# Order and waits of four residual loads in a hybrid decoder layer

## The chip, the cores and the metric

One Trainium2 chip, one of its cores. The metric is the device time of one launch in microseconds, here the median of three runs. TensorE multiplies, VectorE, ScalarE and GpSimd do the rest of the arithmetic; SyncE (SP in the profile) only issues transfers. GpSimd and ScalarE can issue transfers too.

## What is computed

One decoder layer over 2048 positions of width 1024, in float32. A pre-norm, one input projection to q, k, v and a pooling input u; sliding-window attention of 8 query heads over 2 key heads (window 128, with sinks and a relative bias); a causal pooling mixer of four groups; then both are projected by one matrix back into the residual. A SwiGLU feed-forward part and a gated per-layer embedding follow. The lines that matter for the change:

```python
hn = rmsnorm(h, g_attn_norm[i])
z = hn @ w_in[i]                       # input projection, "z" below
a = sliding_window_sink_attention(q, k, v, attn_sinks[i], rel_bias)
m = multiscale_pool_mixer(u, w_pool[i], pool_scale[i])
h = h + jnp.concatenate([a, m], axis=-1) @ w_out[i]    # output projection, "out" below
```

## The kernel before

Each float32 operand is split into a high and a low part, and a product is three matmuls (high by high, high by low, low by high). The 2048 positions are four tiles of 512 (t = 0 to 3), held with features on the partitions. The first part of the kernel runs the sections z(0), z(1), out(0), z(2), out(1), z(3), out(2), out(3). A z section has ten weight panels, an out section eight, all numbered in one row: z(2) is panels 28 to 37, out(1) is 38 to 45 (`OUT_AT[1]` is 38), z(3) begins at 46. Each panel is taken in two halves. The semaphore `panel_used` counts the panels that TensorE has finished, so a wait for 39 means that panel 38 is used.

An out section makes its output in two halves of four panels each (e = 0 and e = 1) in the same four PSUM banks, 24 matmuls per panel (L2616 to L2618). With the fourth panel of a half, VectorE adds each finished bank to the residual rows (`add_out`, L2030 to L2032) and so frees it: TensorE opens bank b of the second half only when add b of the first half is done. For every tile but the first, `add_out` first waits until `h_landed` has counted all four residual loads of the tile.

From panel 28 on the weight panels come in both parts from a scratch tensor (`w_parts<-w_split`, two transfers of 512 KB a panel, L963), issued by GpSimd two panels ahead of their use, in order with GpSimd's arithmetic: squares added for the norms (`add_squares`, L930) and the powers of the q/k norm (`powers_qk`, L974).

SP issues the rest in an order written out by hand. In out(1) these are the chunks of x of tile 3 (`load_chunk`, L651, eight of 256 KB into a stage of four slots, read by ScalarE and VectorE for the norm of z(3)) and the residual rows of tile 1 (`load_h`, L668, four of 512 KB). `load_h(1, b)` waits for the second norm of tile 0 to be scaled and its rows to be stored, as both tiles use one buffer `h`. `load_chunk(3, 0)` waits until the scaled rows of tile 0 (L636, from the same stage) are stored; chunks 4 to 7 wait for the chunk that held their slot to be used (its low part and its square done). ScalarE takes chunk k with half 2 + k of the section, without a wait for TensorE, and VectorE makes the low part of chunk 4 ahead of the adds of banks 0 and 1, that of chunk 5 ahead of the adds of banks 2 and 3. At half 9 follow transposes of q and k of the next tile, at half 13 the transpose of the added squares.

```python
def load_h(t, b):
    ...
    sp.wait_ge(n2_done, 4 * t)
    sp.wait_ge(h1_stored, 64 * t)
    sp.dma_start(h_of(t)[:, 2 * b:2 * b + 2, :], x_pair(t, b)).then_inc(h_landed, 16)
# add_out, VectorE
dve.wait_ge(h_landed, 64 * t)
# out section, TensorE, ahead of bank b
if first and e == 1:
    pe.wait_ge(out_added, 8 * t + b + 1)
```

Of the kernel before, what the change touches and what calls it, by code (L numbers as in the profile page):

```python
# [120 lines left out]
def build(nc, x, p, w_in, w_out, g_attn, g_q, g_k, sinks, rel_bias, w_pool, pool_scale, g_ffn,  # L121
# [13 lines left out]
    with ctx:  # L135
# [329 lines left out]
        def h_of(t):  # L465
            return h_last if t == NT - 1 else h
# [11 lines left out]
        def x_pair(t, b):  # L478
            return x[t, :, 2 * b:2 * b + 2, :]
# [86 lines left out]
        def _(sp):  # L566
# [7 lines left out]
            def load_z(t, c):  # L574
                if t < 2:
                    load(Z_AT[t] + c, z_panel(t, c))
                elif t == 2 and c == 0:
                    store_parts(SPLIT_END - 2)
                    store_parts(SPLIT_END - 1)

            def load_out(t, c):
                if t == 0:
                    load(OUT_AT[t] + c, out_panel(c))
# [50 lines left out]
            def store_n2(t, b):  # L634
                sp.wait_ge(n2_done, 4 * t + b + 1)
                sp.dma_start(hnT_d[t, :, 2 * b:2 * b + 2, :], normed(t, b)).then_inc(n2_stored[b % 2], 16)  # L636
# [7 lines left out]
            def load_chunk(t, k):  # L644
                if k >= 4:
                    sp.wait_ge(nlo, 8 * t + k - 3)
                    sp.wait_ge(sq_done, 8 * NORM1[t] + k - 3)
                elif t == 3:
                    sp.wait_ge(n2_stored[0], 32)
                    sp.wait_ge(n2_stored[1], 32)  # L650
                sp.dma_start(stage[:, k % 4, :], x[t, :, k, :]).then_inc(x_landed[k % 4], 16)  # L651

            def store_h1(t):
                sp.wait_ge(out_added, 8 * t + 8)
                for b in range(NB):
                    sp.dma_start(h1_d[t, :, 2 * b:2 * b + 2, :], h_of(t)[:, 2 * b:2 * b + 2, :]).then_inc(h1_stored, 16)

            def load_h(t, b):
                if t == 3:
                    sp.wait_ge(tqk, 24)  # L660
                    sp.wait_ge(vstaged, 12)
                    sp.wait_ge(qred, 16)
                else:
                    sp.wait_ge(n2_done, 4 * t)
                    sp.wait_ge(h1_stored, 64 * t)
                if b == 0 and t > 1:
                    sp.wait_ge(h_landed, 64 * (t - 1))
                sp.dma_start(h_of(t)[:, 2 * b:2 * b + 2, :], x_pair(t, b)).then_inc(h_landed, 16)  # L668
# [180 lines left out]
            for t in range(NT - 1):  # L849
                for c in range(10):  # L850
                    load_z(t + 1, c)
                    for half in (2 * c - 2, 2 * c - 1):
                        if t and half in SCALE2_AT:
                            store_n2(t - 1, SCALE2_AT[half])
                    if t and c == 3:
                        sp.wait_ge(panel_used, Z_AT[t + 1] + 2)
                        store_h1(t - 1)
                    if t == 0 and c in (7, 8):
                        load_chunk(2, 2 * c - 14)
                        load_chunk(2, 2 * c - 13)  # L860
                    if t == 2 and c >= 9:
                        load_h(2, 0)
                for c in range(8):
                    load_out(t, c)
                    if t == 1 and c < 3:
                        if c:
                            sp.wait_ge(panel_used, OUT_AT[1] + c)
                        for k in ((0, 1), (2, 3), ())[c]:
                            load_chunk(3, k)
                        for b in ((), (0, 1), (2, 3))[c]:  # L870
                            load_h(1, b)
                    if t < 2:
                        for k in {3: (4,), 4: (5, 6), 5: (7,)}.get(c, ()):
                            load_chunk(t + 2, k)
                    if t == 2 and c < 3:
                        load_h(2, c + 1)
                    if t == 2 and 3 <= c < 7:
                        load_h(3, c - 3)
# [1686 lines left out]
        def _(pe):  # L2565
# [370 lines left out]
            def down_step_of(half, s):  # L2936
                i, k, n = s // FPAIRS, s % FPAIRS, STEPS_D * half + s
                banks = (BS0, BS1)[i % 2]
                _, a_at, w_at = down_pair(s)
                ah, al = d_hi[s % SLOTS][:, a_at, :], d_lo[s % SLOTS][:, a_at, :]  # L2940
                wh, wl = d_hi[s % SLOTS][:, w_at, :], d_lo[s % SLOTS][:, w_at, :]
                fresh = i in (FIRST, FIFTH, SECOND)
                pe.wait_ge(d_lo_done, n + 1)
                for b in range(NB):
                    if k == 0 and i == FIRST and b == 0:
                        pe.wait_ge(n2_done, 4 * NT)
                        pe.wait_ge(cu_done, 3 * FPAIRS * (half + 1) - 2)
                    elif k == 0 and i == FIFTH:
                        pe.wait_ge(hid_done, 4 * FPAIRS * (half + 1))
                    elif k == 0 and i >= 2:  # L2950
                        pe.wait_ge(down_added, 4 * (PRODUCTS * half + i - 2) + b + 1)
                    dst = bank[banks[b]][:, :]
                    cols = slice(b * P, (b + 1) * P)
                    mm(dst, wh[:, cols], ah, start=fresh and k == 0, stop=False, skip_group_check=True)  # L2954
                    mm(dst, wh[:, cols], al, start=False, stop=False, skip_group_check=True)  # L2955
                    ins = mm(dst, wl[:, cols], ah, start=False, stop=k == FPAIRS - 1, skip_group_check=True)  # L2956
                    if k == FPAIRS - 1 and b < HALF_SUMS:
                        ins.then_inc(down, 1)
                ins.then_inc(down_step, 1)
# [160 lines left out]
```

## Time and profile before

| | |
|---|---|
| median of three runs | 2022.88 us (2021.23 to 2026.4) |
| the profiled execution | 2023.94 us, its span 2022.1 us |
| TensorE busy | 1993.7 us (99%) |
| VectorE, ScalarE, GpSimd busy | 69%, 45%, 27% |
| mean DMA rate | 159 GB/s |

Times in the rows are microseconds from the span's start. TensorE's busy share is the time in which any matmul was in flight, so it hides gaps only where they are short; what it waited for is listed apart. A granted clock of 1.00 is 2.4 GHz, one of 0.50 is 1.2 GHz.

### The profile page before, as it was taken

The page shows a single profiled execution, that of the slowest core. Times are in us where ns is not written, and L with a number is a line of the kernel's source. Part 1 is how long each engine was busy: PE and PEld are TensorE (multiplying, and loading weights), DVE is VectorE, ACT ScalarE, POOL GpSimd, SP SyncE. Part 2 cuts the span into 40 slices and gives each one's busy share as a digit, 9 for nine tenths or more (in the row PEclk, how much of TensorE's full clock was granted, in tenths as well). Part 3 has the DMA queues.
Part 4 walks back from the last instruction along what each step waited for, and adds up shares of the span by engine and source line. Part 5 has one row for each costly group of instructions (what it writes and reads, how often), then busy time and mean ns, then how long its engine had stood idle before and what let it go on. Part 6 is the DMA issues. An engine that isn't in the chain of part 4 may idle for free.

```text
span 2022.1 us, 26167 instructions
## 1 busy us (share of the span) xinstructions
PE 1993.7 (99%) x9469; PEld 1649.7 (82%) x9469; DVE 1397.4 (69%) x1896; ACT 905.6 (45%) x1489; POOL 547.7 (27%) x674
## 2 busy tenths in 40 slices
PE   9999999999999999999999999999999999999998
PEld 7887877877788888888888888788888888888887
DVE  4686664667696675666788667966556556988684
ACT  5584743757533333333333454533333333334452
POOL 5454644644322343341000131300000000000333
PEclk9999999999999999999999999999999999999999
DMA  8758556573944543544916126632232237534235
GB/s 202 202 178 261 188 186 220 168 249 113 352 139 140 178 141 120 177 138 166 331 42 197 38 94 258 200 120 68 69 115 68 68 111 238 198 91 139 84 106 206
DMA packets 198944, 321.46 MB, mean 159 GB/s; under 512 B 15557, under 2 KB 117325, under 8 KB 197536
## 3 DMA queue, kind: packets, MB, share of 16 engines
q1 hardware_dynamic: 170368, 223.45, 34.7%
q0 software_dynamic: 28304, 96.34, 13.8%
q8 instruction: 75, 1.23, 0.2%
q14 instruction: 53, 0.43, 0.1%
q10 hardware_dynamic: 144, 0.00, 0.0%
HBM read 237.93 MB, written 82.19 MB: 158 GB/s over the span
## 4 chain that ended last, share of the span: by engine, by line
PE 85%; DVE 6%; issue 3%; DMA 3%; ACT 2%; POOL 1%; SPq 0%; DVEq 0%; ACTq 0%; POOLq 0%
PE bank L2917 13%; PE bank L2919 13%; PE bank L2921 13%; PE bank L2954 7%; PE bank L2955 7%; PE bank L2956 7%; PE bank L2616 2%; PE bank L2592 2%; PE bank L2618 2%; PE bank L2594 2%; PE bank L2617 2%; PE bank L3033 2%; PE bank L3032 2%; PE bank L3031 2%; PE bank L2593 2%
## 5 line engine op out<-in xcount | busy, mean ns | idle before, releaser
L2917 PE MATMUL bank<-a_hi,ring_hi 128*128 128x512 f32 x1232 | 480.6, 390 | 2.8 <-ACT u L1501 2.2
L2919 PE MATMUL bank<-a_lo,ring_hi 128*128 128x512 f32 x1232 | 480.1, 390 | 0.0
L2921 PE MATMUL bank<-a_hi,ring_lo 128*128 128x512 f32 x1232 | 479.9, 389 | 0.0
L2917 PEld LDWEIGHTS bank<-a_hi,ring_hi 128*128 128x128 f32 x1232 | 231.6, 188 | 52.8 <-DVE ring_lo L2168 3.6
L2919 PEld LDWEIGHTS bank<-a_lo,ring_hi 128*128 128x128 f32 x1232 | 231.7, 188 | 48.1
L2921 PEld LDWEIGHTS bank<-a_hi,ring_lo 128*128 128x128 f32 x1232 | 231.7, 188 | 48.0
L2954 PE MATMUL bank<-d_hi 128*128 128x512 f32 x616 | 239.8, 389 | 0.0
L2956 PE MATMUL bank<-d_hi,d_lo 128*128 128x512 f32 x616 | 239.7, 389 | 0.0
L2955 PE MATMUL bank<-d_lo,d_hi 128*128 128x512 f32 x616 | 239.6, 389 | 0.0
L1587 ACT ACTIVATE d_hi<-keep 128x1024 fp32r<-128x1024 f32 x132 | 139.9, 1061 | 201.7 <-PE bank L2956 184.6
L1143 POOL DMA_DIRECT2D hidden_T<-hid x88 | 47.7, 542 | 612.3 <-DVE hid L2204 602.5
L2298 DVE TENSOR_TENSOR d_lo<-keep,d_hi 128x1024 fp32r<-128x1024 f32 x132 | 164.4, 1248 | 52.3 <-ACT d_hi L1587 52.1
L1496 ACT ACTIVATE ring_hi<-raws 128x1024 fp32r<-128x1024 f32 x80 | 84.7, 1058 | 212.2 <-PE bank L2921 191.1
L2168 DVE TENSOR_TENSOR ring_lo<-raws,ring_hi 128x1024 fp32r<-128x1024 f32 x80 | 99.9, 1249 | 86.9 <-ACT ring_hi L1496 86.9
L930 POOL TENSOR_TENSOR acc<-acc,sq 128x512 f32<-128x512 f32 x72 | 115.6, 1606 | 96.3 <-ACT sq L1247 90.5
L2956 PEld LDWEIGHTS bank<-d_hi,d_lo 128*128 128x128 f32 x616 | 115.6, 188 | 24.2
L2954 PEld LDWEIGHTS bank<-d_hi 128*128 128x128 f32 x616 | 115.6, 188 | 23.9
L2955 PEld LDWEIGHTS bank<-d_lo,d_hi 128*128 128x128 f32 x616 | 115.6, 188 | 23.7
L2168 DVE TENSOR_TENSOR ring_lo<-t,ring_hi 128x1024 fp32r<-128x1024 f32 x63 | 86.1, 1367 | 59.4 <-ACT ring_hi L1496 59.4
L1496 ACT ACTIVATE ring_hi<-t 128x1024 fp32r<-128x1024 f32 x63 | 66.6, 1057 | 104.3 <-DVE t L2154 104.3
L930 POOL TENSOR_TENSOR acc<-sq 128x512 f32<-128x512 f32 x12 | 17.6, 1467 | 346.7 <-ACT sq L1247 346.7
L1501 ACT ACTIVATE u<-bank 128x512 f32<-128x512 f32 x86 | 50.4, 592 | 84.0 <-PE bank L2921 84.0
(312 smaller groups left out, 4082.1 us busy)
## 6 DMA issues: line engine op xcount, KB each, us to landing
w_parts<-w_split POOLq DMA_DIRECT2D x88, 512.0 KB, 4.7
g_parts<-gate_split SPq DMA_DIRECT2D x56, 512.0 KB, 4.5
hidden_T<-hid POOLq DMA_DIRECT2D x88, 256.0 KB, 2.3
raws<-in_w_gate SPq DMA_DIRECT2D x80, 256.0 KB, 4.7
raws<-in_w_up SPq DMA_DIRECT2D x80, 256.0 KB, 5.3
keep<-hidden_T SPq DMA_DIRECT2D x66, 256.0 KB, 3.8
keep<-in_w_down SPq DMA_DIRECT2D x44, 256.0 KB, 4.3
other<-hidden_T SPq DMA_DIRECT2D x44, 256.0 KB, 6.6
```

Source lines behind the costliest of these rows:

```text
L930: nc.gpsimd.tensor_tensor(into[:, :], slots[:, 0, :] if j == 1 else into[:, :], slots[:, j % 2, :], ALU.add).then_inc(acc_done, 1)
L1496: nc.scalar.activation(ring_of(half, m)[0][:, :, :], ring_source(half, m), ACT.Copy).then_inc(ring_hi_done, 1)
L1501: nc.scalar.activation(dst[:, g, :], psum[:, :], ACT.Copy).then_inc(signal, 1)
L1587: nc.scalar.activation(d_hi[s % SLOTS][:, :, :], down_pair(s)[0], ACT.Copy).then_inc(d_hi_done, 1)
L2168: nc.vector.tensor_tensor(lo[:, :, :], ring_source(half, m), hi[:, :, :].bitcast(F32), ALU.subtract).then_inc(ring_lo_done, 1)
L2298: nc.vector.tensor_tensor(d_lo[s % SLOTS][:, :, :], down_pair(s)[0], d_hi[s % SLOTS][:, :, :].bitcast(F32), ALU.subtract).then_inc(d_lo_do ...
L2917: mm(dst[:, :], wh[:, g, cols], a_hi[o][:, k, :], start=fresh and k == 0, stop=False, skip_group_check=True)
L2919: mm(dst[:, :], wh[:, g, cols], a_lo[o][:, k, :], start=False, stop=False, skip_group_check=True)
L2921: ins = mm(dst[:, :], wl[:, g, cols], a_hi[o][:, k, :], start=False, stop=k == 3, skip_group_check=True)
L2954: mm(dst, wh[:, cols], ah, start=fresh and k == 0, stop=False, skip_group_check=True)
L2955: mm(dst, wh[:, cols], al, start=False, stop=False, skip_group_check=True)
L2956: ins = mm(dst, wl[:, cols], ah, start=False, stop=k == FPAIRS - 1, skip_group_check=True)
```

## The change

In out(1), SP's four residual loads are issued elsewhere in the order. Before: chunks 0 and 1 at c = 0; at c = 1, after panel 38 is used, chunks 2 and 3 and loads 0 and 1; at c = 2, after panel 39 is used, loads 2 and 3. After: at c = 0 loads 0 and 1, then chunks 0 and 1; at c = 1, after panel 38, chunks 2 and 3; at c = 2 a wait for panel 39 with nothing behind it; at c = 3, after panel 40, load 2; at c = 4, after panel 41, load 3. Chunks 4 (c = 3), 5 and 6 (c = 4) and 7 (c = 5) keep their places in the code and come behind these loads.

```diff
                 for c in range(8):
                     load_out(t, c)
-                    if t == 1 and c < 3:
+                    if t == 1 and c < 5:
                         if c:
                             sp.wait_ge(panel_used, OUT_AT[1] + c)
-                        for k in ((0, 1), (2, 3), ())[c]:
+                        for b in ((0, 1), (), (), (2,), (3,))[c]:
+                            load_h(1, b)
+                        for k in ((0, 1), (2, 3), (), (), ())[c]:
                             load_chunk(3, k)
-                        for b in ((), (0, 1), (2, 3))[c]:
-                            load_h(1, b)
                     if t < 2:
                         for k in {3: (4,), 4: (5, 6), 5: (7,)}.get(c, ()):
                             load_chunk(t + 2, k)
```

## Rows read from the trace of the kernel before

**Rows 1.** The page: head, and TensorE's part of the busy table.

```profile
span 2022.1 us, 26167 instructions
...
PE 1993.7 (99%) x9469; PEld 1649.7 (82%) x9469; DVE 1397.4 (69%) x1896; ACT 905.6 (45%) x1489; POOL 547.7 (27%) x674
```

**Rows 2.** TensorE's waits, whole span: us in total, times, longest.

```profile
PE bank L2616 <- DMA w_parts<-w_split: 5.6, 2, 4.9
...
PE bank L2917 <- ACT u L1501: 2.2, 1, 2.2
```

**Rows 3.** The chain of waits, 285 to 330: start, length, what.

```profile
296.90 9.29 DMA w_parts<-w_split
```

**Rows 4.** Timeline of TensorE, panels 38 to 42: start, length, line, [idle before].

```profile
290.19 0.39 PE L2616 MATMUL bank<-mix_hi,w_parts 128*128 128x512 f32 x1
...
295.79 0.39 PE L2616 MATMUL bank<-mix_hi,w_parts 128*128 128x512 f32 x1
...
301.01 0.39 PE L2618 MATMUL bank<-mix_hi,w_parts 128*128 128x512 f32 x1
306.33 0.77 PE L2616 MATMUL bank<-mix_hi,w_parts 128*128 128x512 f32 x1 [4.94 <-DMA w_parts<-w_split]
...
311.56 0.40 PE L2616 MATMUL bank<-mix_hi,w_parts 128*128 128x512 f32 x1
...
314.32 0.39 PE L2616 MATMUL bank<-mix_hi,w_parts 128*128 128x512 f32 x1
...
319.76 0.39 PE L2616 MATMUL bank<-mix_hi,w_parts 128*128 128x512 f32 x1
```

**Rows 5.** Stretches: us, busy PE, PEld, DVE, ACT, POOL, clock, DMA share, GB/s.

```profile
301.40:306.30 4.90, 0.00 (x0) 0.00 (x0) 0.26 (x1) 0.63 (x1) 3.20 (x4) 0.83 1.07 392
306.33:311.50 5.17, 5.17 (x12) 4.12 (x13) 0.00 (x0) 0.00 (x0) 0.39 (x1) 0.50 1.08 405
...
1316.00:1318.00 2.00, 2.00 (x6) 1.51 (x6) 2.00 (x3) 0.03 (x1) 0.00 (x0) 0.50 0.00 0
```

**Rows 6.** Timeline of SP's transfer issues, 280 to 304.

```profile
280.81 0.32 SPq L636 DMA_DIRECT2D ffn_in_T<-stage  x1
284.08 0.81 SPq L651 DMA_DIRECT2D stage<-in_x  x2
...
296.88 5.45 SPq L668 DMA_DIRECT2D h<-in_x  x4
...
301.43 0.91 SPq L668 DMA_DIRECT2D h<-in_x  x2
302.42 0.95 SPq L651 DMA_DIRECT2D stage<-in_x  x2
```

**Rows 7.** Timeline of GpSimd, 294 to 299.

```profile
294.25 2.06 POOL L974 TENSOR_TENSOR qrs<-qms,minus_half 128x10 f32<-128x10 f32 x1
296.26 2.23 POOL L963 DMA_DIRECT2D w_parts<-w_split  x4
```

**Rows 8.** Transfers by issue (281, 284, 289, 302, 315): KB each, us to landing.

```profile
ffn_in_T<-stage SPq DMA_DIRECT2D x1, 512.0 KB, 3.2
...
stage<-in_x SPq DMA_DIRECT2D x1, 256.0 KB, 3.0
...
w_parts<-w_split POOLq DMA_DIRECT2D x1, 512.0 KB, 4.0
...
h<-in_x SPq DMA_DIRECT2D x1, 512.0 KB, 9.9
...
w_parts<-w_split POOLq DMA_DIRECT2D x1, 512.0 KB, 5.2
```

**Rows 9.** Timelines of ScalarE (chunks 2 and 4) and VectorE (first add).

```profile
299.02 0.72 ACT L1254 ACTIVATE wide_hi<-stage,gains 128x512 fp32r<-128x512 f32 x1 [8.93 <-DMA stage<-in_x]
...
313.71 0.72 ACT L1254 ACTIVATE wide_hi<-stage,gains 128x512 fp32r<-128x512 f32 x1 [8.34 <-DMA stage<-in_x]
...
315.89 0.69 DVE L2032 TENSOR_TENSOR h<-bank,h 128x512 f32<-128x512 f32 x1 [0.66 <-PE bank L2618]
```

## The prediction

> **What bounds the kernel now.** I read the page's busy table first. TensorE is busy 1993.7 us of a span of 2022.1 [rows 1], so a change elsewhere pays or costs only where it moves one of the few gaps of TensorE. The list of what TensorE waited for shows how few they are: the longest single one, 4.9 us, is the first matmul line of the output projection (L2616) waiting for a weight panel (`w_parts`), and the next is 2.2 us and far away in the feed-forward part [rows 2]. The longest gap lies in the very stage that the diff touches, the output projection of tile 1 (panels 38 to 45).
>
> The chain of waits passes there through one transfer, 296.90 plus 9.29 us, to 306.19 [rows 3]: the second half of panel 40. TensorE's timeline gives the pace. Panel 38 starts at 290.19 and panel 39 at 295.79; panel 39's last matmul starts at 301.01 [rows 4]. Matmuls stand 0.227 us apart, 24 to a panel, so a panel is 5.45 us and panel 40 was due at 301.24. It starts at 306.33: 5.09 us lost. Then its matmuls are slow until 311.56, and panel 41 starts at 314.32 [rows 4], so panel 40 takes 7.99 us and not 5.45: 2.54 more. The stretches show why. Between 306.33 and 311.50 the granted clock is 0.50 (1.2 GHz, the lower level), and DMA is at 405 GB/s, its limit here [rows 5]. In all this place costs 5.09 + 2.54 = 7.63 us today.
>
> Why was panel 40 late? GpSimd issues it, and reaches the issue late, at 296.26, after its power of the last q/k norm (start 294.25, 2.06 us); there it issues four transfers of 512 KB in a row, panels 40 and 41 [rows 7]. In the same microsecond SP issues two x chunks and then the first two residual loads, `load_h(1,0)` and `(1,1)`, at 296.88 and after; the other two go at 301.43 [rows 6]. So 0.5 MB of chunks, 1 MB of residual and 2 MB of weights share one limit.
>
> **The change, part by part.** The number of transfers is the same (four residual loads of 512 KB, eight chunks of 256 KB); only SP's order and waits change.
>
> (a) Residual loads 0 and 1 go ahead of chunks 0 and 1, with no panel wait. What they wait for themselves (`n2_done` 4, `h1_stored` 64) is met by the time SP passes its last store at 280.81 [rows 6], so they are issued at about 281.2 and 281.7, where SP otherwise sat until 284.08 for that store to land. Their 1 MB at some 0.39 MB per us drains in 2.7 us. Behind them are chunks 0 and 1. ScalarE's next missing chunk is chunk 2, for which it idled 8.93 us until 299.02 [rows 9], so a us of lateness in chunks 0 and 1 costs nothing; without that cover it would be that us. TensorE reads none of this before the next projection.
>
> (b) What that takes out of the rush at 297. Panel 40's second half is issued at 296.90. Alone such a panel load lands in 4.0 us; beside one chunk it takes 5.2 [rows 8]; with everything on it took 9.29 [rows 3]. With chunks 2 and 3 still beside it, I take the 5.2: landed at 302.1, TensorE starts 0.14 later as it does today (306.19 to 306.33), at 302.24. Residual gap: 1.0 us (bounds 0 and 5.09, today's). So 4.1 us of the gap go, and I let the 2.54 of slow clock go with them (bounds 0 and 2.54 kept: a gap of 1 us amid dense work is far from one of 5). Panel 41 is issued behind panel 40 and due only at 307.7.
>
> (c) Residual load 2 now waits until panel 40 is used (c = 3, count 41), about 306.9 + 1.0; chunk 4 follows it. It lands with 4 us or more in hand. ScalarE's square of chunk 3, and with it chunk 7, hang on chunk 4; today chunk 4 is taken at 313.71 [rows 9], now at about 312.
>
> (d) Residual load 3 waits until panel 41 is used (c = 4, count 42). This is the new wait on the path. Each `add_out` (L2030) waits for the sum of all four loads (`h_landed` 64), not for its own rows. The adds of the first half (e = 0) follow panel 41, and panel 42 opens bank b of the second half only after add b (`out_added`). Today the first add starts at 315.89, with all loads landed (301.85 + 9.9 = 311.8, [rows 6, 8]), inside panel 41. After the change it can't start before panel 41 is over and a 512 KB load has made its whole way. Queued behind the waiting SP are chunks 5, 6 and 7; behind the waiting VectorE the low part of chunk 5 and the other adds; behind the waiting TensorE everything.
>
> In figures, with today's pace and 1.0 us for (b): panel 42 is due at 302.24 + 2 x 5.45 = 313.14. The last matmul of panel 41 ends 0.16 after that, SP issues 0.03 later (301.40 to 301.43 today), so at 313.33. How long does the load take? The bound from below is the 256 KB chunk, 3.0 [rows 8]; 0.26 MB more at 0.39 MB per us makes 3.7. From above it is the slowest residual load of today, 9.9 [rows 8], in a rush. At 313.3 panel 43's load and load 2 are about through (1.8 MB from about 308 on), GpSimd's next panel load stands behind the square of chunk 4, and the chunks behind it are in its own queue. So it is near the lone panel load, 4.0, which I take: 317.3. The add is 0.69 us [rows 9], hand-overs 0.14: TensorE resumes at 318.2. Gap: 5.0 us (4.7 to 10.9). Nothing hides it: panel 42's first three matmul groups each need one of the banks. The remaining adds (0.69 each) keep ahead of TensorE, which needs 1.36 us per bank.
>
> A gap of 5.09 was followed by the lower clock, and even the 2.2 us gap in the less dense work at 1311 was: 0.50 at 1316 to 1318 [rows 2, 5]. So I charge 2.54 again (bounds 0 and 2.54).
>
> The Trainium skill, "DMA: Bandwidth & Descriptors" (Anatomy of one DMA), has a load cost about 2.0 us fixed plus its bytes at 436 GB/s; for 512 KB that is an estimate of 3.2 us. Here the one 512 KB transfer that reached this is a store, 3.2 [rows 8]; the lone 512 KB load took 4.0. By the Trainium skill's figure both the gap at panel 40 (to zero) and that at panel 42 (by 0.8) would shrink, and the sum below would be 0.9 faster instead of 0.9 slower.
>
> Sum: today 7.63; after 1.0 + 5.0 + 2.54 = 8.54. Net **+0.9 us**. The execution profiled took 2023.94 (span 2022.1), 1.06 above the median of 2022.88; set against its own time it becomes 2024.8, and against the median **2023.8 us**. The stall is not removed, it is moved from the front of panel 40 to the front of panel 42.
>
> **Rivals.**
>
> Relief only (faster). The rush at 297 was the whole trouble and load 3 is hidden as the loads are today. For it: today the loads land 4 us ahead of the first add. Against: the issue now follows the panel with which the add was due, and L2030 counts all four. Time: 2022.88 - 7.63 + 1.0 = 2016.2.
>
> Clock stays. The second gap is as computed, but TensorE resumes at 2.4 GHz. For it: over the gap of today the mean clock was still 0.83 [rows 5], so it fell only towards the gap's end. Against: both gaps in [rows 2] end in a stretch at 0.50. Time: 2023.8 - 2.54 = 2021.2.
>
> Panel 40 still late. The four panel transfers in a row and the two chunks are rush enough, with the late issue on GpSimd. For it: the issue at 296.26 stays late [rows 7]; against: 1 MB less beside a 1 MB panel. Gap 3 us and a stretch of lower clock: +2.0 to +4.5, some 2027.
>
> Late landing (slower). Place: residual load 3 at the head of panel 42. If it meets panel loads or its landing grows as in a rush, each us beyond 4.0 goes one for one onto the end; the time passes 0.3% slower when it takes over 9.2 us. At 9.9 it is 2022.88 + 0.9 + 5.9 = 2029.7. For it: all four today took over 7; against: the rush is over by then.
>
> **How the numbers follow.** A measurement of this kernel tells about 0.3% (6 us) from no change; its three runs spread by 5.2. Chances: the forecast 0.58, clock stays 0.12, panel 40 still late 0.13, late landing 0.10, relief only 0.07. Of these only relief (faster) and late landing with a small part of "panel 40 still late" (slower) leave the band: faster 0.07, same 0.82, slower 0.11. The range takes in clock stays below (2021.2, less 1.2 for the spread of runs) and panel 40 still late above (2027, and 1 for spread): 2020.0 to 2028.0.
>
> **What the new profile would show.** (a) SP's L668 twice between 281 and 284, chunks 0 and 1 right behind. (b) The wait of L2616 for `w_parts` before panel 40 at 0 to 1.5 us, and no 0.50 in the clock from 302 to 312. (c) L668 alone at about 308. (d) L668 alone at about 313, landing in about 4 us; directly after it the first L2032 of the section, and a TensorE gap of about 5 us ahead of the matmuls of panel 42, released by L2032, with a clock of 0.50 for some 5 us behind it. The prediction is wrong if there is no gap at 313 (then relief holds), if the gap at 301 stays above 3 us, or if the new gap is over 9.

## The result, and the profile after

The changed kernel takes 2026.47 us (median of 20 runs, 2025.33 to 2028.69), the kernel before 2023.16 in the same series. The ratio of the two is 1.0015, with a 95% interval of 1.0010 to 1.0021: 3.3 us slower, a small change but clear of the noise of 20 runs. The execution profiled took 2028.57 us, span 2026.7, against 2023.94 and 2022.1 before.

TensorE's waits in the changed kernel, whole span (us in total, times, longest), which answer to [rows 2]:

```profile
PE bank L2616 <- DVE h L2032: 6.0, 1, 6.0
...
PE bank L2616 <- DMA w_parts<-w_split: 3.0, 2, 2.2
PE bank L2917 <- ACT u L1501: 2.2, 1, 2.2
```

A wait that did not exist before now heads the list: the output projection waiting for an add, 6.0 us. The old wait for a weight panel went from 4.9 to 2.2. SP's timeline (answers to [rows 6]) shows the change done as written:

```profile
280.64 0.32 SPq L636 DMA_DIRECT2D ffn_in_T<-stage  x1
281.06 1.22 SPq L668 DMA_DIRECT2D h<-in_x  x2
283.62 13.01 SPq L651 DMA_DIRECT2D stage<-in_x  x4
309.18 0.33 SPq L668 DMA_DIRECT2D h<-in_x  x1
309.60 0.38 SPq L651 DMA_DIRECT2D stage<-in_x  x1
314.56 0.33 SPq L668 DMA_DIRECT2D h<-in_x  x1
314.98 1.76 SPq L651 DMA_DIRECT2D stage<-in_x  x3
```

Loads 0 and 1 go at 281, load 2 at 309.18 with chunk 4 behind it, load 3 at 314.56 with chunks 5 to 7 behind it. TensorE's timeline at the three places (answers to [rows 4]):

```profile
300.85 0.39 PE L2618 MATMUL bank<-mix_hi,w_parts 128*128 128x512 f32 x1
303.39 0.47 PE L2616 MATMUL bank<-mix_hi,w_parts 128*128 128x512 f32 x1 [2.15 <-DMA w_parts<-w_split]
...
308.93 0.39 PE L2616 MATMUL bank<-mix_hi,w_parts 128*128 128x512 f32 x1
...
314.14 0.39 PE L2618 MATMUL bank<-mix_hi,w_parts 128*128 128x512 f32 x1
...
320.52 0.76 PE L2616 MATMUL bank<-mix_hi,w_parts 128*128 128x512 f32 x1 [5.99 <-DVE h L2032]
...
328.76 0.27 PE L2659 MATMUL bank<-ident,qkn 128*128 128x128 f32 x1
```

Panel 40 was due 0.23 us after 300.85 and starts 2.31 late; it then runs 5.54 us. Panel 42 was due at 314.37 and starts 6.15 late; it runs 8.24 us, not 5.45. VectorE and the chain of waits name what held it:

```profile
319.69 0.69 DVE L2032 TENSOR_TENSOR h<-bank,h 128x512 f32<-128x512 f32 x1 [3.07 <-DMA h<-in_x]
```

```profile
314.56 5.03 DMA h<-in_x
```

Load 3 is issued 0.19 after the due time, lands 5.0 later, the add takes 0.69, and TensorE resumes. The granted clock around the two gaps (columns as in [rows 5]):

```profile
303.40:308.80 5.40, 5.40 (x24) 4.48 (x25) 1.74 (x1) 0.64 (x1) 2.47 (x2) 1.00 0.77 261
318.00:320.50 2.50, 0.00 (x0) 0.01 (x1) 0.81 (x2) 0.24 (x1) 0.00 (x0) 0.78 0.72 245
320.50:325.70 5.20, 5.18 (x12) 4.12 (x13) 5.16 (x6) 3.27 (x6) 3.97 (x5) 0.50 0.30 82
```

The gap at panel 40 leaves the clock at 1.00 (2.4 GHz); the one at panel 42 is followed by 5 us at 0.50 (1.2 GHz).

The ledger of this place, before: 5.09 + 2.54 = 7.63. After: 2.31 + 0.09 + 6.15 + 2.79 = 11.34. The difference of 3.7 agrees with the 3.3 of the medians. (The two profiled executions lie 4.6 us apart; the 0.9 that this place does not hold was not traced.)

### The profile page after: what moved, and what is told of

It is laid out like the page before. It is cut to its first block, busy times and chain, and to the rows that moved or that the text cites. A ratio compares the mean times of both kernels' runs of the same rounds, so it can differ in the third digit from the quotient of the medians.

```text
span 2026.7 us, 26168 instructions
## 1 busy us (share of the span) xinstructions
PE 1993.1 (98%) x9469; PEld 1648.7 (81%) x9469; DVE 1401.6 (69%) x1896; ACT 906.2 (45%) x1489; POOL 547.6 (27%) x674
## 4 chain that ended last, share of the span: by engine, by line
PE 86%; DVE 6%; issue 3%; DMA 2%; ACT 2%; POOL 1%; SPq 0%; DVEq 0%; ACTq 0%; POOLq 0%
PE bank L2917 13%; PE bank L2921 13%; PE bank L2919 13%; PE bank L2955 7%; PE bank L2954 7%; PE bank L2956 7%; PE bank L2616 2%; PE bank L2618 2%; PE bank L2617 2%; PE bank L2592 2%; PE bank L2594 2%; PE bank L3031 2%; PE bank L3033 2%; PE bank L3032 2%; PE bank L2593 2%
## 5 line engine op out<-in xcount | busy, mean ns | idle before, releaser
L2917 PE MATMUL bank<-a_hi,ring_hi 128*128 128x512 f32 x1232 | 480.7, 390 | 2.7 <-ACT u L1501 2.2
L2917 PEld LDWEIGHTS bank<-a_hi,ring_hi 128*128 128x128 f32 x1232 | 231.5, 188 | 52.7 <-DVE ring_lo L2168 3.6
```

What stands on the lines that cost most here:

```text
L2917: mm(dst[:, :], wh[:, g, cols], a_hi[o][:, k, :], start=fresh and k == 0, stop=False, skip_group_check=True)
```

## The experiments

The question was not whether the time moved but which of its parts: the early loads, the late last load, or something that moved along with them. Times are medians. Each ratio is against the kernel before, measured anew in the same series (2023.0 to 2023.5 us), with its 95% interval in brackets. "Theory" and "rival", or theories A and B, are those of the expectation above each result. A gap is idle time of TensorE as one profiled execution shows it. The expectations call the runs e1 to e12, in the order of the sections. The code cuts are against the changed kernel unless the text says otherwise.

### Both late loads back at c = 2

```diff
-for b in ((0, 1), (), (), (2,), (3,))[c]:
+for b in ((0, 1), (), (2, 3), (), ())[c]:
     load_h(1, b)
```

> As the changed kernel, but residual loads 2 and 3 both go at c = 2, after panel 39 is used, as they did before the change. Theory (two separate gaps: the rush before panel 40 and the last residual load before panel 42): the gap before panel 40 stays at the changed kernel's 2.3 us without a stretch of low clock, the gap before panel 42 (6.1 us and 2.6 of slow clock) is gone; today's 7.6 us become 2.3, so 5.3 faster than before, about 2017.8 us. Rival (the transfers of the section as a whole are too many, and what is taken from one place comes back at another): loads 2 and 3 crowd panel 42's load and chunk 4, a gap of 2 to 4 us shows before panel 41 or 42, about 2021.

2021.66 us, ratio 0.9998 (0.9989 to 1.0007). The 6 us gap is gone, but the 5.3 us of gain did not come: the median is 1.7 lower, but the interval has 1 in it, so even that is not shown. TensorE's gaps in this run:

```profile
302.37 0.47 PE L2616 MATMUL bank<-mix_hi,w_parts 128*128 128x512 f32 x1 [1.52 <-DMA w_parts<-w_split]
314.12 0.47 PE L2616 MATMUL bank<-mix_hi,w_parts 128*128 128x512 f32 x1 [0.62 <-DVE h L2032]
318.83 0.50 PE L2616 MATMUL bank<-mix_hi,w_parts 128*128 128x512 f32 x1 [1.70 <-DVE h L2032]
```

Two new gaps of 0.62 and 1.70 stand inside panel 42, ahead of banks 0 and 2, both released by an add. VectorE says what the adds stood behind:

```profile
312.62 0.75 DVE L1812 SCALAR_TENSOR_TENSOR wide_lo<-stage,gains,wide_hi 128x512 fp32r<-128x512 f32 x1 [11.21 <-ACT wide_hi L1254]
313.29 1.28 DVE L2032 TENSOR_TENSOR h<-bank,h 128x512 f32<-128x512 f32 x2
317.42 0.75 DVE L1812 SCALAR_TENSOR_TENSOR wide_lo<-stage,gains,wide_hi 128x512 fp32r<-128x512 f32 x1 [2.85 <-ACT wide_hi L1254]
318.09 1.28 DVE L2032 TENSOR_TENSOR h<-bank,h 128x512 f32<-128x512 f32 x2
```

Not the residual rows but the low parts of chunks 4 and 5, for which VectorE sat idle. Both of my theories missed it: this kernel still has the panel waits at c = 3 and c = 4, and they hold chunks 4 to 7 too. The rival's 2021 came near the time, but it blamed crowding; chunk 4 is issued only at 308.10, after the wait, and then lands in 3.7 us.

### Both late loads at c = 3

```diff
-for b in ((0, 1), (), (), (2,), (3,))[c]:
+for b in ((0, 1), (), (), (2, 3), ())[c]:
```

> As the changed kernel, but load 3 goes one panel earlier, right behind load 2 at c = 3 (after panel 40 is used). Theory: the panel of the last load alone decides; issued at about 309.5 and landed 5 us later at about 314.5, ahead of the first add at about 315.5; no gap before panel 42, the gap before panel 40 stays at 2.3; 2017.8 us. Rival (the load's landing stretches beside panel 43 and chunk 4, 2.3 MB in a row): landing at 316 or later, a gap of 0.5 to 2 us before panel 42, 2018.5 to 2020.

2026.17 us, ratio 1.0013 (1.0004 to 1.0022): as slow as the changed kernel, and both expectations missed by far. The gap before panel 42 is 5.34 us with its slow clock. The releaser is again the add, but ahead of it stands this:

```profile
317.02 0.75 DVE L1812 SCALAR_TENSOR_TENSOR wide_lo<-stage,gains,wide_hi 128x512 fp32r<-128x512 f32 x1 [16.12 <-ACT wide_hi L1254]
317.69 1.28 DVE L2032 TENSOR_TENSOR h<-bank,h 128x512 f32<-128x512 f32 x2
```

Chunk 4 is issued at 308.71, behind 1 MB of residual in SP's queue and beside panel 43, and takes 7.5 us. Load 3, which takes 6.8, has landed before it. "The last load's panel alone decides" falls: whichever comes last of load 3 and chunk 4 decides.

### The late part alone

```diff
-for b in ((0, 1), (), (), (2,), (3,))[c]:
-    load_h(1, b)
 for k in ((0, 1), (2, 3), (), (), ())[c]:
     load_chunk(3, k)
+for b in ((), (0, 1), (), (2,), (3,))[c]:
+    load_h(1, b)
```

> Only the second part of the change: loads 0 and 1 stay behind chunks 2 and 3 (c = 1, after panel 38 is used), loads 2 and 3 go at c = 3 and c = 4. Theory: both gaps at once, the old 7.6 us before and in panel 40 and the new 8.7 before and in panel 42; 8.7 slower than before, about 2031.8 us. Rival (the early loads matter for nothing, the change costs by the late load alone and the gap before panel 40 shrinks because loads 2 and 3 left the rush): the gap before panel 40 is 2.3 as in the changed kernel, about 2026.4 us.

2031.96 us (four runs), ratio 1.0039 (1.0025 to 1.0053), 8.65 over before: both gaps at once.

```profile
306.74 0.76 PE L2616 MATMUL bank<-mix_hi,w_parts 128*128 128x512 f32 x1 [4.16 <-DMA w_parts<-w_split]
325.75 0.77 PE L2616 MATMUL bank<-mix_hi,w_parts 128*128 128x512 f32 x1 [5.24 <-DVE h L2032]
```

So loads 0 and 1 beside panel 40 make its long gap, and taking them away is worth 5.5 us by the medians (2031.96 against 2026.47). The early part of the change gained; the late part lost more. (Loads 2 and 3 are away from the rush in this run too, and the gap at panel 40 is still 4.16, so the early loads matter by themselves.)

### Load 3 behind chunks 5 and 6

```diff
 for k in {3: (4,), 4: (5, 6), 5: (7,)}.get(c, ()):
     load_chunk(t + 2, k)
+if t == 1 and c == 4:
+    load_h(1, 3)
```

> As the changed kernel, but load 3 is issued behind chunks 5 and 6 at c = 4, and no longer ahead of them. Theory (each us that the last load lands later goes one for one onto the end): issue about 0.8 us later and 0.5 MB more ahead of it in the queue, landing 1.3 to 2 us later, gap before panel 42 of 7.4 to 8 us, 1.3 to 2 us slower than the changed kernel, some 2028.2 us. Rival (the gap is set by something else that releases with it, the low part of chunk 5 or the clock): no difference from the changed kernel's 2026.5, within 0.5 us.

2028.12 us, ratio 1.0025 (1.0016 to 1.0034); the gap is 7.66 us, 1.67 more than in the changed kernel, and the median is 1.65 higher. The load's lateness goes onto the end.

```profile
322.20 0.76 PE L2618 MATMUL bank<-mix_hi,w_parts 128*128 128x512 f32 x1 [7.66 <-DVE h L2034]
```

### No panel waits at c = 3 and c = 4

```diff
-if t == 1 and c < 5:
+if t == 1 and c < 3:
...
-    for b in ((0, 1), (), (), (2,), (3,))[c]:
+    for b in ((0, 1), (), (2, 3))[c]:
```

> As the run with loads 2 and 3 at c = 2 (e1), but without the panel waits at c = 3 and c = 4, which in the changed kernel and in that run also hold back chunks 4 to 7. Theory A (the change moved a second thing: the low parts of chunks 4 and 5 stand ahead of the adds on VectorE, and the new waits make these chunks late): the 0.6 and 1.7 us gaps that e1 still has inside panel 42 go, only some 1.5 to 2.3 us ahead of panel 40 stay; 2 to 2.5 us faster than e1, about 2019.3 us, and surely faster than before. Theory B (loads 2 and 3 beside panel 42's load are the cause): no difference from e1's 2021.7.

2019.53 us, ratio 0.9984 (0.9975 to 0.9993). The 1.70 gap is gone, as theory A had it, and the median is 2.1 us under that of "Both late loads back at c = 2"; the two intervals just overlap, so the profile is the better evidence. One gap of 1.03 is left ahead of panel 42: chunk 4, issued at 304.32 behind loads 2 and 3, took 10.7 us, and ScalarE took it at 315.09.

```profile
stage<-in_x SPq DMA_DIRECT2D x1, 256.0 KB, 10.7
```

```profile
317.34 0.47 PE L2616 MATMUL bank<-mix_hi,w_parts 128*128 128x512 f32 x1 [1.03 <-DVE h L2032]
```

The execution profiled was the slowest of the eleven (2022.70), with a gap of 2.6 us near the kernel's start, far from the change. It is one execution, so the 1.03 is taken as about 1 us.

### Panel 40 issued earlier

```diff
+if t == 2 and half == 19:
+    load_parts(OUT_AT[1] + 2)
 powers_qk(t, QK_POWERS_AT[t][half])
```

(The issue at the head of out(1) goes; the rest is as in the last run.)

> As e5_no_late_waits, and GpSimd issues panel 40 ahead of its last q/k power (some 2.5 us earlier, about 293.6). Theory A (what is left of the gap before panel 40 is the late issue on GpSimd): panel 40 lands at about 300, no gap, 1.5 to 2 us faster than e5, about 2017.5 us. Theory B (what is left is the rush of chunks 2 and 3 and panel 41 beside it): panel 40's second half is already under way before they start, so it would gain as well, but the gap would move ahead of panel 41, for which the power then delays the issue to about 297.5: no gain.

2021.52 us, ratio 0.9987 (0.9978 to 0.9996): no gain. The late issue on GpSimd is indeed what is left of the gap at panel 40, for with the issue ahead of the power there is none. But the gap ahead of panel 42 grew:

```profile
317.42 0.47 PE L2618 MATMUL bank<-mix_hi,w_parts 128*128 128x512 f32 x1 [2.22 <-DVE h L2034]
```

Counted from the start of panel 38, TensorE is due at panel 42 some 2.0 us sooner than in the last run, but the add comes only 0.8 sooner, behind chunk 4 again (9.9 us to land). It isn't theory B's gap ahead of panel 41. By these two profiles panel 42 still starts 0.8 us sooner; that the median is 2.0 higher they don't explain.

### Chunks free, loads as changed

```diff
-for k in {3: (4,), 4: (5, 6), 5: (7,)}.get(c, ()):
+for k in ({2: (4, 5, 6), 5: (7,)} if t == 1 else {3: (4,), 4: (5, 6), 5: (7,)}).get(c, ()):
```

> As the changed kernel, residual loads 2 and 3 at c = 3 and c = 4, but chunks 4, 5 and 6 are issued at c = 2 ahead of those waits, so that load 3 travels with nothing behind it and no chunk is late. Theory A (in the changed kernel load 3 is the later of the two and sets the first add): the gap ahead of panel 42 stays, released by the first add, itself by the transfer of load 3, at 4.5 to 6 us with its slow clock; 2025 to 2026.5 us. Theory B (the chunks held back by the waits are what costs): the gap is gone or below 2 us, some 2019 to 2020 us.

2026.66 us, ratio 1.0017 (1.0008 to 1.0026), the changed kernel's time. VectorE makes chunk 4's low part at 307.94 and waits for the load:

```profile
319.13 1.29 DVE L2032 TENSOR_TENSOR h<-bank,h 128x512 f32<-128x512 f32 x2 [10.44 <-DMA h<-in_x]
```

In the changed kernel load 3 is the binding one, and freeing the chunks alone brings nothing.

### Panel 41 held until panel 40 has landed

```diff
+if t == 1 and half == 2:
+    pool.wait_ge(parts_landed[parts_slot(40)], 32 * (12 // SLOTS_W + 1))
```

(Here `OUT_AT[1] + 2` is written as 40; the base is the run without the late waits.)

> As e5_no_late_waits, but GpSimd issues panel 41 only when panel 40 has landed. Theory A (panel 41's transfers share the engines with panel 40's and stretch them): panel 40 lands about 1 us sooner, its gap drops from about 1.7 to below 1, panel 41 still lands by 307; 0 to 1 us faster than e5. Theory B (transfers of one queue go one after the other, panel 41 takes nothing from panel 40): the gap is the same as in e5, and the time within 0.5 us, some 2019.3.

2023.85 us, ratio 1.0003 (0.9994 to 1.0013). Panel 40's gap is 1.59 against 1.76, within the 1.36 to 1.95 that the profiles of this place show, and not below 1. So theory A falls: what panel 41 takes from panel 40 is too little to be seen. The hold makes panel 41 itself late, by 2.09 us. The trace shows a second thing, which neither theory asked for. SP's order is that of the base run, but chunk 4, issued at 302.44 behind the same two loads, lands in 4.7 us and not in 10.7, and the gap ahead of panel 42 is gone:

```profile
stage<-in_x SPq DMA_DIRECT2D x1, 256.0 KB, 4.7
```

So it was not SP's own queue alone that made chunk 4 late there; GpSimd's panels in flight beside it did their part. The median is 4.3 us above the base run's, the profile accounts for about 1 of it (panel 42 starts 26.1 us after panel 38, against 25.2), and the rest stays open.

### All four loads at c = 0

```diff
-for b in ((0, 1), (), (), (2,), (3,))[c]:
+for b in ((0, 1, 2, 3), (), ())[c]:
```

(Also no panel waits beyond c = 2.)

> All four residual loads at c = 0, ahead of chunks 0 and 1; chunks 2 and 3 at c = 1; nothing else waits for a panel beyond c = 2. Theory A (in e5 the one gap left behind panel 41 is chunk 4, which took 10.8 us behind loads 2 and 3): with these gone from 303, chunk 4 lands within some 6 us of its issue, no gap ahead of panel 42, only the 1.5 to 2.3 us ahead of panel 40; some 2018.5 us. Theory B (the loads only move the crowd, 2 MB from 281 delay chunks 0 and 1 and panel 39): ScalarE waits some 3 us more for chunks 0 and 1, which is hidden, but if panel 39 is late too a new gap of 1 to 3 us stands ahead of it; 2020 to 2021.5.

2017.90 us, ratio 0.9972 (0.9961 to 0.9982): 5.6 us faster than before, the lowest median of all. Its only gap in the section, and VectorE's part at the old place of trouble:

```profile
302.18 0.47 PE L2616 MATMUL bank<-mix_hi,w_parts 128*128 128x512 f32 x1 [1.36 <-DMA w_parts<-w_split]
```

```profile
306.07 0.75 DVE L1812 SCALAR_TENSOR_TENSOR wide_lo<-stage,gains,wide_hi 128x512 fp32r<-128x512 f32 x1 [4.99 <-ACT wide_hi L1254]
309.26 0.69 DVE L2032 TENSOR_TENSOR h<-bank,h 128x512 f32<-128x512 f32 x1 [2.44 <-PE bank L2618]
```

The add waits for TensorE again, as it should. ScalarE waited 2.39 us for chunk 0, hidden, as theory B had said; theory B's gap ahead of panel 39 did not come.

### Chunks 4 and 5 ahead of loads 2 and 3

```diff
-for k in ((0, 1), (2, 3), (), (), ())[c]:
+for k in ((0, 1), (2, 3), (4, 5))[c]:
     load_chunk(3, k)
+if t == 1 and c == 2:
+    for b in (2, 3):
+        load_h(1, b)
```

(Loads 0 and 1 stay at c = 0, chunks 6 and 7 at c = 4 and c = 5, and nothing waits for a panel beyond c = 2. The cut is against the kernel without the late waits.)

> As e5_no_late_waits, but chunks 4 and 5 are issued at c = 2 ahead of residual loads 2 and 3. Theory A (chunk 4's low part is what the first adds wait behind in e5): chunks 4 and 5 land by about 308, loads 2 and 3 by about 313 with 2 us in hand, no gap ahead of panel 42; 0.5 to 1 us faster than e5, some 2018.7. Theory B (whoever of the 1.5 MB comes last sets the adds): the loads land at 315 or later, gap as in e5; 2019.5.

2018.56 us, ratio 0.9975 (0.9965 to 0.9985), no gap ahead of panel 42, as theory A had it. Ordering the 1.5 MB the other way is enough to remove the 1 us left in "No panel waits"; "Panel 41 held" above shows that it is not the only way.

### Each half's adds wait for their own rows

```diff
-if t:
-    dve.wait_ge(h_landed, 64 * t)
+if t == 1:
+    dve.wait_ge(ident_landed, 48)
+if t > 1 or t and e:
+    dve.wait_ge(h_landed, 64 * t - 32)
```

(Loads 0 and 1 of tile 1 count on `ident_landed`, free by then, so the counts of `h_landed` that later waits ask for are 32 lower; SP's order is the changed kernel's.)

> The changed kernel's order and waits on SP, but the adds of the first half of tile 1 wait for loads 0 and 1 alone, whose rows they read, and only the second half's adds wait for loads 2 and 3. Theory A (the count of all four in one semaphore puts load 3 on the path): the 6 us gap ahead of panel 42 and its slow clock go; what stays is the low part of chunk 5 ahead of the adds of banks 2 and 3, as chunk 5 stands behind load 3 on SP and lands at about 320: a gap of 1.5 to 2.5 us ahead of bank 2 of panel 42, and the 2 us ahead of panel 40; some 2020 us. Theory B (the adds would be late without load 3 as well, since chunk 4 lands only at 315): the gap ahead of panel 42 is still above 2 us, in all some 2022 us or more.

2024.05 us, ratio 1.0001 (0.9992 to 1.0010). Load 3 is off the path, and chunk 4 takes its place:

```profile
316.35 0.47 PE L2618 MATMUL bank<-mix_hi,w_parts 128*128 128x512 f32 x1 [3.18 <-DVE h L2034]
```

```profile
314.85 0.75 DVE L1812 SCALAR_TENSOR_TENSOR wide_lo<-stage,gains,wide_hi 128x512 fp32r<-128x512 f32 x1 [13.95 <-ACT wide_hi L1254]
315.51 1.28 DVE L2034 TENSOR_TENSOR h<-bank,h 128x512 f32<-128x512 f32 x2
```

Theory B was right on the gap and the time; theory A's low part of chunk 5 ahead of bank 2 is there too, but costs only 0.50. The new waits delay two things, and removing one uncovers the other.

### Own rows and free chunks

The last two edits together, chunks as in "Chunks free, loads as changed".

> As e11, and chunks 4, 5 and 6 issued at c = 2 ahead of the later waits. Theory A: neither the loads nor the chunks are late for an add, no gap from panel 41 on; only the gap ahead of panel 40 stays at 1.5 to 2.3 us; some 2018 us, the fastest or level with e9. Theory B (something else than loads and chunks holds the adds): a gap of over 1 us stays ahead of panel 42, 2019.5 or more.

2018.75 us, ratio 0.9974 (0.9963 to 0.9985). No gap but the 1.80 at panel 40, with SP's loads 2 and 3 exactly where the change put them.

```profile
303.48 0.47 PE L2618 MATMUL bank<-mix_hi,w_parts 128*128 128x512 f32 x1 [1.80 <-DMA w_parts<-w_split]
```

By the medians, the two edits alone gained nothing ("Chunks free") and 2.4 us ("Own rows") on the changed kernel's 2026.5; together they gained 7.7. That is the mark of two waits side by side, of which the later decides. This run, "Chunks 4 and 5 ahead of loads 2 and 3" and "All four loads at c = 0" lie within one another's intervals, so which of the three is fastest is not shown.

## Why the prediction came out as it did

The forecast was 2023.8 us, no change that a measurement tells, in 2020.0 to 2028.0. The median is in the range and within 0.3% of before; but the net came out at +3.3 and not +0.9: two terms missed in size, and step (c) overlooked what else the new waits delay. The range is 8 us wide and holds the kernel before too, so that the time lies in it says little. What was borne out is the mechanism: one stall shortened, another made, each where and by what it was said.

**(a) Early loads.** Right. They are issued at 281.06, chunks 0 and 1 right behind the landed store, and ScalarE waited 0.61 us for chunk 0, hidden.

**(b) The gap before panel 40.** The mechanism was right ("The late part alone" shows it by putting the loads back), the clock stayed up in the profile as expected, but the term "residual gap 1.0" was mis-sized: 2.31, and the wait of 2.15 is above the 0 to 1.5 given as a sign. I had taken the 5.2 us of one panel transfer beside one chunk. That was a misreading of the rows: 5.2 and 4.0 are first halves of a panel, and TensorE waited for a second half. The second halves of the same two panels took 5.9 and 4.6 in the kernel before:

```profile
w_parts<-w_split POOLq DMA_DIRECT2D x1, 512.0 KB, 5.9
...
w_parts<-w_split POOLq DMA_DIRECT2D x1, 512.0 KB, 4.6
```

With 5.9 the gap would have been put at 1.7. The chain has panel 40's second half at 6.51 us:

```profile
296.75 6.51 DMA w_parts<-w_split
```

There are two chunks beside it and not one, which may be the rest. The same place shows 1.36 to 1.95 us of wait in the ten other profiles with early loads and GpSimd's usual issue, so the 2.15 is at the high end of what it does, and 1.0 was too low in any case. That no slow clock followed is borne out by all eleven profiles at this place, but at 2.15 us it was near to luck: a gap of 2.2 us elsewhere went either way (last section).

**(c) Load 2 and chunk 4.** Load 2 as said (landed in 3.6 us). Chunk 4 was to be taken "at about 312"; ScalarE took it at 315.11, as it was issued 1.5 us later (the gap of (b) comes before it) and took 5.5. In the changed kernel that is hidden behind load 3. But I wrote off chunks 4 to 7 as if they only followed, when the new waits at c = 3 and c = 4 hold them and VectorE's adds stand behind two of them. The step failed as a reading of what is queued: with load 3 cured, chunk 4 alone costs 3.2 us and a slow clock ("Own rows"). No rival of mine had it.

**(d) Load 3.** Mechanism, place and releaser right: issue after panel 41, landing, add, TensorE, then 0.50 in the clock. Mis-sized: the landing, 5.0 and not 4.0, hence a gap of 6.15 and not 5.0. The slow clock cost 2.79 against 2.54. The premise of the 4.0 failed: panel 43's load was to be about through when load 3 is issued, but its second half lands only at about 316.3, and the transfer engines are still at their limit in the microsecond after the issue at 314.56 (columns as in [rows 5]):

```profile
314.56:315.56 1.00, 0.00 (x0) 0.00 (x0) 0.00 (x0) 0.45 (x1) 0.00 (x0) 1.00 1.14 389
```

In "Chunks free", where load 3 took 3.8 us, the same microsecond moves 78 GB/s. That fits, but does not settle it: in "The late part alone" it moves 367 GB/s, and load 3 took 4.3.

The 3.2 us that the prediction estimated from the Trainium skill ("DMA: Bandwidth & Descriptors", Anatomy of one DMA, a fit for transfers that GpSimd issues, where SP issues load 3) was further off in this kernel: the last load took 3.8, 4.3 and, in the changed kernel and in "Own rows", 5.0 us.

The step on the clock has a misreading too, without effect on the sum: the gap of 2.2 us at 1311 was said to lie in less dense work. TensorE is busy 2.90 of the 2.90 us before it (last section).

The sum, term by term: predicted 1.0 + 5.0 + 2.54, measured 2.31 + 6.15 + 2.79 and 0.09 beside.

**The rivals.** Relief only is out (the gap stands at 6.0). Clock stays is out (5 us at 0.50). Panel 40 still late held in part (2.3, not 3, and no slow clock). Late landing held in part, 1 us of it; "Load 3 behind chunks 5 and 6" shows that its rule (lateness goes onto the end) is sound.

## What to carry to other kernels

When a wait is put into a queue's hand-written order, list everything behind it until the next wait, and for each transfer find the engine that reads it and what stands behind that reading in the engine's own order: here two x chunks, not needed by TensorE for another 25 us or more, held the adds that free its banks. A semaphore that counts a whole tile makes the last load's time the time of every row; either give each half its own count and free what queues behind, or issue all loads early. If the buffer is free early, the plain answer does as well as any tried here: all four loads issued 16 to 20 us earlier than before, ahead of the rush (2017.9 us). And read the price of a transfer from the very transfer that is waited for: the second half of a pair took 0.6 to 1.0 us longer than the first here.

## What the runs showed of the hardware

Eight gaps of 3.2 us or more stand in the profiles' output projections: 3.2 ("Own rows"), 4.2 and 5.2 ("The late part alone"), 4.8 ("Chunks free"), 4.9 (before), 5.3 (both at c = 3), 6.0 (changed) and 7.7 ("Load 3 behind chunks"). Each was followed by a stretch at a granted clock of 0.50, and the panel behind it took 1.5 to 2.9 us longer than the same panel at 1.00, waits inside it left out.

At about 2.2 us it went either way. The 2.15 of the changed kernel and the 2.22 of "Panel 40 issued earlier" left the clock at 1.00. But one gap of 2.2 us in the feed-forward part, ahead of L2917, stands in all fourteen profiles with nearly the same length (2.22 to 2.27): seven have a stretch at 0.50 behind it (before and changed among them), seven have none. First the kernel before, ahead of its gap (which ends at 1313.51) and behind it, then "Both late loads back at c = 2", behind a gap that ends at 1311.60:

```profile
1308.00:1310.90 2.90, 2.90 (x15) 2.39 (x13) 2.90 (x2) 0.88 (x1) 0.00 (x0) 1.00 0.00 0
1315.00:1318.00 3.00, 3.00 (x9) 2.32 (x8) 3.00 (x3) 1.02 (x2) 0.00 (x0) 0.50 0.00 0
```

```profile
1313.00:1316.00 3.00, 3.00 (x14) 2.46 (x14) 3.00 (x3) 1.12 (x2) 0.00 (x0) 1.00 0.00 0
```

Shorter ones differ too: a gap of 1.88 us early in "Panel 40 issued earlier" had 0.50 behind it, one of 2.09 in "Panel 41 held" had not. So a gap's price here is not its length alone, and near 2.2 us the same gap can cost more in one execution than in the next (1.7 us of slow matmuls at 1315 in the kernel before). That may be part of why the runs of one kernel spread, and why the medians of "Panel 40 issued earlier" and "Panel 41 held", which have gaps of 2.22 and 2.09, stand above what one profile of each accounts for; no run here tests it.

The clock can fall after the matmuls have resumed. In "Own rows" it was still up when TensorE resumed at 316.35, and fell some 1.5 us later, in the midst of its matmuls:

```profile
316.35:318.50 2.15, 2.15 (x8) 1.79 (x9) 0.44 (x1) 0.00 (x0) 0.37 (x1) 0.84 0.90 306
318.50:321.00 2.50, 2.05 (x5) 1.04 (x4) 1.36 (x3) 2.12 (x4) 0.80 (x1) 0.50 0.04 15
```

The other surprise was how far the landing of one 256 KB chunk, chunk 4, spreads: 3.7 us ("Both late loads back at c = 2"), 5.5 (changed, behind one residual load), 7.5 (both at c = 3, behind two) and 10.7 ("No panel waits", behind two, with GpSimd's panels in flight). What is queued ahead of it is not the whole of it: behind two loads it took 4.7 us when panel 41 was held back.
